# A side stage spread over 30 steps of its main stage instead of 22, in a two-block transformer kernel

**Trace summary.** How to read it: one execution, slowest core, us unless ns; L and a number is a source line. 1 busy time by engine, 2 the same in 40 slices (tenths; PEclk the granted TensorE clock), 3 DMA queues, 4 the chain that set the end, 5 groups by cost and what they waited for, 6 DMA issues and landing times.

```text
span 4221.5 us, 86468 instructions
## 1 busy us (share of the span) xinstructions
PE 3953.2 (94%) x36764; PEld 2356.2 (56%) x36764; DVE 2288.9 (54%) x4047; ACT 1553.7 (37%) x2591; POOL 721.6 (17%) x831
## 2 busy tenths in 40 slices
PE   8999899899999999999989989889999988998998
PEld 4444875444444444555558876664454437886663
DVE  5773456687443133577543335657678653345656
ACT  2121565200000011233235556672234225556762
POOL 0001310000110000001123322240001113332140
PEclk9999999999999999999999999999999999999999
DMA  4432012344341554344542212223344542221331
GB/s 131 135 114 80 2 71 98 113 150 140 113 166 50 190 186 135 116 154 149 179 154 77 78 42 76 78 78 100 100 164 163 180 151 75 71 60 52 91 103 70
DMA packets 349565, 468.01 MB, mean 111 GB/s; under 512 B 55383, under 2 KB 252791, under 8 KB 348224
## 3 DMA queue, kind: packets, MB, share of 16 engines
q1 hardware_dynamic: 298176, 266.26, 20.6%
q0 software_dynamic: 51008, 196.23, 13.4%
HBM read 328.14 MB, written 147.86 MB: 113 GB/s over the span
## 4 chain that ended last, share of the span: by engine, by line
PE 81%; DVE 7%; issue 5%; ACT 4%; DVEq 2%; DMA 1%; POOL 0%; POOLq 0%; PEld 0%; PEldq 0%; ACTq 0%
PE psum L492 21%; PE psum L1081 13%; PE psum L708 12%; PE psum L3546 11%; PE psum L2737 4%; PE psum L463 3%; PE psum L2753 3%; PE psum L2723 2%; PE psum L3084 2%; PE psum L2037 1%; PE psum L3588 1%; ACT arena L2805 1%; DVE arena L2857 1%; ACT arena L2827 1%; PE psum L433 1%
## 5 line engine op out<-in xcount | busy, mean ns | idle before, releaser
L492 PE MATMUL psum<-arena 128*128 128x512 f32 x2352 | 1028.4, 593 | 8.6 <-DVEq L222 3.7
L492 PEld LDWEIGHTS psum<-arena 128*128 128x128 f32 x2352 | 443.5, 189 | 552.1 <-issue 536.5
L3546 PE MATMUL psum<-arena 64*64 64x64 f32 (+7 forms) x16704 | 537.6, 241 | 60.3 <-issue 35.7
L1081 PE MATMUL psum<-arena 128*128 128x512 f32 x1344 | 583.4, 595 | 9.7 <-DMA arena<-w_down 3.9
L708 PE MATMUL psum<-arena 128*128 128x512 f32 x1232 | 536.7, 595 | 5.8 <-POOLq L222 3.9
L3546 PEld LDWEIGHTS psum<-arena 64*64 64x64 f32 (+2 forms) x16704 | 461.7, 141 | 131.1 <-issue 71.7
L1081 PEld LDWEIGHTS psum<-arena 128*128 128x128 f32 x1344 | 254.5, 190 | 328.9 <-issue 319.0
L2857 DVE CUSTOM_DVE_ANT_0 arena<-psum,arena 128x512 f32<-128x512 f32 (+3 forms) x532 | 292.8, 590 | 202.0 <-PE psum L2737 193.9
L708 PEld LDWEIGHTS psum<-arena 128*128 128x128 f32 x1232 | 232.6, 190 | 303.1 <-issue 292.5
L2805 ACT COPY arena<-psum 128x1024 f32<-128x1024 f32 (+5 forms) x290 | 254.5, 878 | 168.9 <-PE psum L2723 160.4
L2737 PE MATMUL psum<-arena 64*128 64x512 f32 (+3 forms) x1192 | 260.6, 528 | 15.1 <-DVE arena L2857 11.6
(11 more groups left out here) (399 smaller groups left out, 4656.1 us busy)
## 6 DMA issues: line engine op xcount, KB each, us to landing
arena<-w_in SPq DMA_DIRECT2D x86, 512.0 KB, 5.9
proj<-arena SPq DMA_DIRECT2D x172, 256.0 KB, 2.0
arena<-w_mod POOLq DMA_DIRECT2D x24, 1024.0 KB, 5.6
arena<-down_sum SPq DMA_DIRECT2D x40, 512.0 KB, 3.8
arena<-proj POOLq DMA_DIRECT2D x31, 640.0 KB, 4.8
arena<-proj SPq DMA_DIRECT2D x28, 640.0 KB, 7.0
arena<-w_down SPq DMA_DIRECT2D x30, 512.0 KB, 3.7
x_home<-arena POOLq DMA_DIRECT2D x26, 512.0 KB, 3.7
```

What stands on the lines that cost most here:

```text
L492: ins = pe.matmul(ps[:, b, :], L[:, k, :], R[:, k, :], start=(p in ("P1", "P5", "P6", "P7") and k == 0), stop=(k == KT // 2 - 1), skip_gro ...
L1081: ins = pe.matmul(self.bank(j, b), self.left(p, j, left, *g)[:, k - g[0], :], R[:, k - k0, :], start=(x in ("P1", "P5", "P6", "P7") and k ...
L3546: return pe.matmul(out, lhsT, rhs, start=first, stop=last, skip_group_check=not (first and last))
```

**Starting point.**

- time, median of 3 runs: 4223.71 us (4218.32 to 4230.68)
- time of the profiled execution: 4223.32 us
- span of the profile: 4221.5 us
- busy: TensorE, VectorE, ScalarE, GpSimd: 94%, 54%, 37%, 17%
- chain that ended last: TensorE, VectorE, ScalarE: 81%, 7%, 4%
- projections of the second block, with `GqaPrep` beside them: about 2059 to 2177 us and 3408 to 3465 us of the span

**Task.**

```python
def gqa_kv(kx, vx):
    return (_rms_norm(kx.reshape(B, T, GQA_KV_HEADS, HEAD_DIM), k_norm),
            vx.reshape(B, T, GQA_KV_HEADS, HEAD_DIM))
def gqa_q(qx):
    return _rms_norm(qx.reshape(B, qx.shape[1], GQA_Q_HEADS, HEAD_DIM), q_norm)
gk_l = _apply_axial_rope(gk_l, cos, sin)          # x * cos + rotated * sin
gq_l = _apply_axial_rope(gqa_q(aq_l), cos, sin)
```

**Modification.** Each `j` of `GqaPrep` takes seven steps instead of five: one more `yield` on every engine ahead of the turned product's step, and one more behind it, ahead of the next sums. The stage has 30 steps instead of 22, and the gap behind it is two steps instead of six. No instruction is added or left out; their order in each engine's stream is another.

```diff
-        self.steps = 22
+        self.steps = 30
     def run_pool(self, pool):
@@
             yield
             yield
             yield
+            yield
             pool.wait_ge(Dv.sem, Dv.at(j, "out"))
@@
             yield
+            yield
             if j < 2:
                 pool.wait_ge(done, self.out[j] + 16)
                 load(j + 2)
@@ second_block
         heads = GqaPrep(side, gemm, proj, kx, vx, a["rope_cos"], a["rope_sin"], par, x_at)
-        heads.gap = 6
+        heads.gap = 2
         gemm.pace = lambda n: 8 <= n < 16 or n >= 20
```

**Predicted.** The prediction took TensorE to bound both stretches. A gain of 17.5 us against a price of 13.7 us gave about -4 us, so 4220 us, between 4212 and 4229 us.

**Effect.** About level: a run takes 0.35% more time than it did.

The changed kernel took 4234.58 us (median of 11 runs, 4229.71 to 4237.12) and the kernel before 4218.33 us (11 runs): ratio 1.0035, 95% interval 1.0027 to 1.0042. It is slower by 16 us, and outside the range.

The account below looks back on a forecast made before the run.

Parts of the forecast that it names:

- gain of 17.5 us: Inside both layers' projections: about 13.5 us of TensorE's waits go and about 4 us of fallen clock come back.
- price of 13.7 us: At the end of both layers' projections: 12.2 us of later meeting plus 1.5 us for a slower next stage start.
- the tail: Behind each projection's last main step: last turned product, VectorE 3.9 us, GpSimd's issues 3.3 us; 6.1 us more a layer.
- the prediction's wait for VectorE's norm: TensorE's wait ahead of the turned product, 8.3 us in four places, longest 4.8 us; one added step would shorten it.
- The clock's part: Turned product behind the 4.8 us wait took 3.37 instead of 1.73 us; two or three such places return about 4 us.
- a slower start of the next stage: Behind the projections, the next stage starts slower at a fallen clock: 1.5 us in the price.
- The way to a slower end that the prediction named: Late key stores hold up next stage's second loads, some 6 us a layer, and half the waits stay: near 4238 us.

**Why the prediction was wrong.**

The prediction was 4220 us (4212 to 4229), about 4 us faster: a gain of 17.5 us from waits and a fallen clock inside the two projections against a price of 13.7 us for a tail behind them. The kernel became 16 us slower, ratio 1.0035.

**The main cause: the tail costs 14.2 us a layer, not 6.1 us, because GpSimd arrives at the stage's meeting only when its stores have landed.** The prediction saw that the last turned product, VectorE's three operations and the six key stores move behind the last main step, and that all engines meet only then. It counted 3.9 us for VectorE and 3.3 us for the issues, and both were right (2175.12 to 2178.99 us, 2179.27 to 2182.52 us). It took the issues' end for GpSimd's arrival and put nothing on the landing. The arrival is a drain, and between the last issue and the drain's end 8.2 us passed, about the longest landing of a store (8.1 us). TensorE stood still for 15.7 us in each layer instead of the 7.6 us that the sum gives behind the turned product; before it was 1.5 us. The twice 8.2 us left out are 16.4 of the 20 us between the -4 us of the prediction and the +16 us measured.

Three runs show it. With the six key stores issued from SyncE's queue and nothing else moved, the idle time fell from 15.7 to 4.2 us in each layer, and GpSimd's drain in layer one from 9.2 to 0.05 us. With half of the bytes in each of the six stores, the time from the last issue to the drain's end fell from 8.16 to 3.79 us, and the idle time to 11.4 us. And the kernel before, with its five-step turns and only its fourth turn moved behind the last main step, had the same 15.6 us in each layer and was slower by 23 us (ratio 1.0054, 1.0036 to 1.0072). What the prediction missed could be read in the trace of before: these same stores landed after 3.3 to 9.0 us, and GpSimd's drain behind them took 10.07 us. It cost nothing there, since it ran under the last six products of 3.45 us.

On a store's length the Trainium skill (DMA: Bandwidth & Descriptors, section "Anatomy of one DMA — SWDGE (gpsimd) path") puts most of about 2 us of fixed cost into the confirmation that the last byte has landed, and adds the bytes over 436 KB per us; by that one store of 320 KB (327,680 bytes) would be an estimated 2.8 us. This trace shows 3.3 to 8.1 us for six that follow one another closely; the measurement decides.

**The gain was mis-sized too: 9.1 us of waits went, not 13.5.** One of the places did not lose its wait but handed it on. In layer two the prediction's wait for VectorE's norm ahead of the first turned product had been 3.2 us (3369.6 us in the trace of before). With the product one step later, TensorE meets the drain of VectorE first (row `PE psum L492 <- DVEq L222: 3.8`), which lies behind the same norm in VectorE's stream:

```profile
3382.09 1.55 DVE L4217 SCALAR_TENSOR_TENSOR arena<-arena 128x1280 f32<-128x1280 f32 x1
3383.56 0.68 DVE L555 TENSOR_TENSOR arena<-arena 128x512 f32<-128x512 f32 x1
...
3384.34 6.70 PE L492 MATMUL psum<-arena 128*128 128x512 f32 x8 [3.79 <-DVEq L222]
```

From the laying out of the steps this is the meeting of another side stage, the one that writes the bias band (28 + 64 steps and a gap of one); that it is this meeting is read from the code, not shown by a run. The waits were 14.8 us and are 1.9 + 3.8 = 5.7 us.

**The clock's part was of the right kind.** Behind the 3.8 us wait eight records took 6.70 us instead of 3.45 us, as the four behind the 4.8 us wait of before had taken 3.37 us instead of 1.73 us. The granted clock of the first stretch below, right behind the wait, is 0.53 of full speed, close to the lower of the two levels (1.2 and 2.4 GHz); of the second, once the engine had been busy again, it is 1.00 (columns: us, busy us and instructions by engine, granted clock, DMA share, GB/s):

```profile
3384.40:3390.80 6.40, 6.40 (x8) 2.65 (x9) 0.00 (x0) 1.19 (x1) 0.00 (x0) 0.53 0.00 0
3392.80:3399.60 6.80, 6.80 (x17) 2.96 (x16) 5.40 (x6) 0.63 (x1) 0.57 (x1) 1.00 0.02 8
```

Before, three such places lost some 5.4 us (3.58, 4.04 and 3.37 us where full speed gives 1.73, 2.15 and 1.73 us); after, this one loses 3.25 us, so about 2 us came back, not 4.

**The sum with measured terms**: waits and clock -9.1 - 2.1 = -11.2 us; idle time between the stages 2 x 14.2 = +28.4 us; a slower start of the next stage, 2 x 0.8 = +1.6 us (from its first product to the product of line 3588: 7.55 us instead of 6.76 us). That is +18.8 us; the next stage of layer two starts 17.5 us later, and the measured times differ by 16 us. The sum is some 3 us too high, and the two profiled executions end only 11.0 us apart; where the rest comes back behind layer two's projection is not shown.

**The way to a slower end that the prediction named was the wrong one for this kernel, and yet real.** It let the late key stores hold up the next stage's second loads, at 6 us a layer. In the changed kernel no such wait is seen: the whole stage starts late, and the second loads are issued from 2194.74 us, 3.9 us after its first product. It appeared as soon as the meeting was made early: with the key stores on SyncE's queue the stage began after 4.2 us of idle time, SyncE's queue, busy with the stores, came to the second loads only 15.9 us after its first product, and TensorE then waited 6.5 and 6.7 us, so that of the 23 us of idle time that went only about 8 arrived in the time (ratio 1.0015, 1.0003 to 1.0027).

**Is the wider spacing itself slow?** No run says so: with the gap ahead of the side stage cut from six steps to one, so that the wide turns end inside the projection, the ratio is 0.9998 (0.9989 to 1.0007). It did not show a gain either, since TensorE waited 10.9 us for GpSimd's drain at meetings inside the projection, 9.9 us of it at the meeting in front, now early, and still 3.8 us a layer at the end. The nearest comparison is of two kernels with the same tail and 15.6 to 15.8 us of idle time in each layer: with five-step turns the ratio was 1.0054 (1.0036 to 1.0072), with seven-step turns 1.0035 (1.0027 to 1.0042), and TensorE's waits for the side stages were 16.1 and 5.7 us. By that the wider turns are worth an estimated 8 us, but the two intervals overlap, so the gain is not shown.

**What to carry to other kernels.**

In this kernel GpSimd, which had issued stores and then drained to arrive at a meeting, arrived when they had landed: price such a tail by the landing rows and the drain's own record, not by the issue rows. No other engine's drain behind its own stores was tried. When side work is spread wider, count its steps against those of the main stage, and keep enough main work behind the last store to cover the chain, the issues and the landing. And a wait that is given slack may only be found again at the next meeting in the same stream; look what else waits for the same instruction before taking its whole length as gain.

**What the runs showed of the hardware that was not expected.**

- GpSimd's drain behind six stores of 320 KB ended 8.2 us after the last issue; with 160 KB each it ended 3.8 us after it. The chain shows this time as "issue", but the drain has a record of its own: 9.2 us long behind its stores, 0.05 us with the stores on SyncE's queue.
- Six stores of the same rows took 3.2 us to issue from GpSimd's queue (0.53 to 0.57 us each), but 6.8 us from SyncE's, with the third at 0.93 us and the fourth and fifth at 1.53 and 1.54 us. The timeline of the kernel with the key stores on SyncE's queue:

```profile
2173.94 6.84 SPq L4148 DMA_DIRECT2D kx<-arena  x6
```
